# Layer 0's modulation loaded by halves of its columns, with h, the small columns and two half column tiles between the halves

**Trace summary.** How to read it: one execution, slowest core, us unless ns; L and a number is a source line. 1 busy time by engine, 2 the same in 40 slices (tenths; PEclk the granted TensorE clock), 3 DMA queues, 4 the chain that set the end, 5 groups by cost and what they waited for, 6 DMA issues and landing times.

```text
span 2750.8 us, 39500 instructions
## 1 busy us (share of the span) xinstructions
PE 2486.5 (90%) x14416; PEld 1958.2 (71%) x14416; DVE 1323.5 (48%) x1893; ACT 583.7 (21%) x1122; POOL 1322.0 (48%) x1012
## 2 busy tenths in 40 slices
PE   1498999898999999999978999999999999999994
PEld 1276777676777777778866777777677777777773
DVE  7725633765555554564233453265555554235344
ACT  0211210122222222231022021022322222333000
POOL 7165346333444444656635534633344444555774
PEclk9999999999999999999989999999999999999997
DMA  9646326421111113454323522531111111222521
GB/s 354 255 158 219 114 78 229 153 92 47 62 62 62 61 56 115 151 190 145 100 105 121 190 79 78 196 111 54 54 62 55 62 62 62 69 77 73 203 86 75
DMA packets 82912, 314.94 MB, mean 114 GB/s; under 512 B 9975, under 2 KB 10231, under 8 KB 76951
## 3 DMA queue, kind: packets, MB, share of 16 engines
q1 hardware_dynamic: 76608, 295.53, 30.9%
q10 hardware_dynamic: 6108, 16.83, 1.7%
HBM read 303.93 MB, written 8.39 MB: 114 GB/s over the span
## 4 chain that ended last, share of the span: by engine, by line
PE 75%; DVE 17%; ACT 2%; issue 2%; DVEq 1%; POOLq 1%; POOL 1%; ACTq 1%; DMA 0%; SPq 0%
PE bank L536 15%; PE bank L538 14%; PE bank L537 14%; DVE arena L1345 9%; DVE acc L1345 5%; PE bank L926 4%; PE bank L928 4%; PE bank L927 4%; PE bank L516 2%; PE bank L725 2%; PE bank L696 1%; DVE tiny L1345 1%; PE bank L509 1%; ACT arena L938 1%; PE bank L717 1%
## 5 line engine op out<-in xcount | busy, mean ns | idle before, releaser
L1297 POOL CAST w_hi<-ring 128x1024 fp32r<-128x1024 f32 (+1 forms) x328 | 351.8, 1072 | 1340.0 <-PE bank L538 1093.0
L1301 POOL TENSOR_TENSOR w_lo<-ring,w_hi 128x512 fp32r<-128x512 f32 (+1 forms) x648 | 904.6, 1416 | 48.0 <-issue 1.3
L536 PE MATMUL bank<-h_hi,w_hi 128*128 128x512 f32 x2048 | 879.0, 429 | 7.1 <-POOLq L1303 3.4
L538 PE MATMUL bank<-h_hi,w_lo 128*128 128x512 f32 x2048 | 807.8, 394 | 0.2 <-issue 0.2
L537 PE MATMUL bank<-h_lo,w_hi 128*128 128x512 f32 x2048 | 806.2, 394 | 0.0
L536 PEld LDWEIGHTS bank<-h_hi,w_hi 128*128 128x128 f32 x2048 | 390.1, 190 | 109.4 <-issue 31.9
L538 PEld LDWEIGHTS bank<-h_hi,w_lo 128*128 128x128 f32 x2048 | 388.5, 190 | 88.6
L537 PEld LDWEIGHTS bank<-h_lo,w_hi 128*128 128x128 f32 x2048 | 390.5, 191 | 79.4 <-issue 13.5
L938 ACT ACTIVATE arena<-bank 128x512 f32<-128x512 f32 (+4 forms) x348 | 164.6, 473 | 818.3 <-PE bank L538 256.1
L926 PE MATMUL bank<-w_hi,h_hi 128*128 128x512 f32 x512 | 203.6, 398 | 8.8 <-POOLq L1303 7.8
L928 PE MATMUL bank<-w_hi,h_lo 128*128 128x512 f32 x512 | 201.5, 393 | 0.0
(11 more groups left out here) (191 smaller groups left out, 2581.7 us busy)
## 6 DMA issues: line engine op xcount, KB each, us to landing
ring<-in_stream SPq DMA_DIRECT2D x352, 512.0 KB, 3.3
yT<-in_stream SPq DMA_DIRECT2D x128, 512.0 KB, 4.7
yT<-in_mod SPq DMA_DIRECT2D x32, 1024.0 KB, 6.9
arena<-in_x SPq DMA_DIRECT2D x1, 4096.0 KB, 16.1
arena<-in_x ACTq DMA_DIRECT2D x4, 1024.0 KB, 10.4
x_norm<-arena ACTq DMA_DIRECT2D x4, 1024.0 KB, 9.3
arena<-x_norm ACTq DMA_DIRECT2D x4, 1024.0 KB, 10.7
out<-arena SPq DMA_DIRECT2D x4, 1024.0 KB, 3.9
```

What stands on the lines that cost most here:

```text
L536: mm(PJ[b][:, :], hi, h_hi[:, k, :], start=(k == 0), stop=False)
L538: last = mm(PJ[b][:, :], lo, h_hi[:, k, :], start=False, stop=(k == KT - 1))
L1297: pool.tensor_copy(w_hi[:, par, 0:w], ring[:, slot, 0:w])
L1301: pool.tensor_tensor(w_lo[:, par, at], ring[:, slot, at], w_hi[:, par, at].bitcast(F32), ALU.subtract)
```

**Timings so far.**

- median of 3 runs: 2755.75 us (2751.17 to 2757.74)
- the profiled execution's own time: 2752.6 us
- its span: 2750.8 us
- PE busy: 2486.5 us, 90% of the span
- DVE busy: 1323.5 us, 48%
- ACT busy: 583.7 us, 21%
- POOL busy: 1322.0 us, 48%
- mean granted clock of TensorE, of full speed: 0.976
- moved by DMA: 314.94 MB, mean 114 GB/s
- loads of in_mod: 32 of 1024 KB each
- load of x: 4096 KB

**Computes.**

```python
c_act = jax.nn.silu(c)
for l in range(DEPTH):
    mod = c_act @ w_mod[l] + b_mod[l]
    shift, scale, gate = jnp.split(mod, 3, axis=-1)
    h = x * (1.0 + scale[:, None, :]) + shift[:, None, :]
    p = h @ w_in[l]
    ...                     # three kinds of attention heads on the columns of p
    y = jnp.concatenate([y_nsa, y_gdn, y_sb], axis=-1) @ w_out[l]
    x = _layernorm(DEEPNORM_ALPHA * x + (1.0 + gate[:, None, :]) * y, ln_g[l], ln_b[l])
```

**Modification.** Layer 0's modulation is loaded as two phases of 16 items. An item is two steps of k of one half of the columns (128 x 2 x 1024, as many bytes as before). Phase 0 gives the shift and scale of k = 0 to 7, phase 1 those of k = 8 to 15. In SP's order x comes behind ten items; two small columns and the first halves of tiles 0 and 1 come behind phase 0, and the rest of the small columns and the second halves behind ten items of phase 1. Between the phases PE does h and the small columns of k = 0 to 7 and the first halves of tiles 0 and 1; their second halves run behind the rest of h, one ahead of the gates' transposes and one behind them. DVE puts additions of phase 1 between its steps of h. The order of h and the half tiles is the same in layer 1. PE's loop over the groups is unrolled, and h's steps go through raw instead of arena 16 to 19.

```diff
+            load_mods(0, 10)
+            sp.wait_ge(S("act_ready"), 2)
+            sp.dma_start(xres, x[0].rearrange("(t p) n -> p t n", p=P)).then_inc(S("x_in"), 16)
+            load_mods(10, KT)
+            load_early(0, 0, NS)
+            load_mods(KT, KT + 10)
+            sp.dma_start(sm_all[:, :], small[0]).then_inc(S("small_in"), 16)
+            load_early(0, NS, EARLY)
+            load_mods(KT + 10, 2 * KT)
...
-            reduce_mod(acc0[0], 1)
-            pe.wait_ge(S("mod_copied"), 1)
-            reduce_mod(acc0[1], 2)
+            reduce_mod_0(0)
...
-                for k in range(KT + 3):
...
+                for k in range(KT // 2 + 3):
+                    transposed(k)
+                    if k >= 3:
+                        small_product(k - 3)
+                early_half(0, 0)
+                early_half(1, 0)
+                if l == 0:
+                    pe.wait_ge(S("mod_copied"), 1)
+                    reduce_mod_0(1)
+                for k in range(KT // 2 + 3, KT + 3):
                     if k < KT:
...
+                        transposed(k)
+                    small_product(k - 3)
+                early_half(0, 1)
                 if l == 0:
                     pe.wait_ge(S("mod_copied"), 2)
                 pe.wait_ge(S("small_copied"), l + 1)
...
                 last.then_inc(S("smallT_done"), 1)
+                early_half(1, 1)
                 pe.wait_ge(S("g_ready"), l + 1)
...
-                with pe.Fori(0, KVH) as g:
+                for g in range(KVH):
...
-                    load_tile(0)
-                    load_tile(1)
+                    if g:
+                        load_tile(0)
+                        load_tile(1)
...
-                    copy_group(0, v_raw[0])
+                    copy_tile(split_of_group(l, g) + 3, v_raw[0], 0)
...
+            dve.wait_ge(S("bmod_in"), 32)
+            add_mods_0(0, KT)
+            sync().then_inc(S("mod_sum"), 1)
+            add_mods_0(KT, KT + 2)
...
+                    take_mods_0(0)
+                    for phase in range(2):
+                        first = phase * (KT // 2)
+                        for k in range(first, first + KT // 2 + 2):
+                            if k < first + KT // 2:
+                                even(k)
+                            if k >= first + 2:
+                                low(k - 2)
+                            if phase == 0 and k % 2:
+                                add_mods_0(KT + 2 + k // 2, KT + 3 + k // 2)
+                        if phase == 0:
+                            add_mods_0(KT + 7, 2 * KT)
+                            sync().then_inc(S("mod_sum"), 1)
+                            take_mods_0(1)
```

More of the change, by code:

```diff
@@ L423, in side_place, with early, mod_item @@
             return at % NS, at // NS + g * (len(SIDE[l]) // NS)
+        EARLY = 2 * SMALL_HALVES
+        def early(p):
+            pair, odd = divmod(p, 2)
+            return ("small", pair // 2 * 2 + odd, 0) if pair % 2 == 0 else ("C", odd, pair // 2)
+        def mod_item(p):
+            phase, p = divmod(p, KT)
+            return phase, p // (KT // 2), p % (KT // 2) * 2
         turn_of_out = [(HALVES_AT[l] + LAYOUTS[l]["out"]) // NS for l in range(DEPTH)]
@@ L434, in _ @@
                 .then_inc(S("const_in"), 16)
[L436 to L441, removed]
-            for l in range(layers):
[L444 to L451, removed]
+            def load_mods(first, end):
[5 more added lines that the diff above has]
+                                     "a p n -> p a n")).then_inc(S(f"side_in{p % NS}"), 16)
@@ new lines, in load_early @@
+            def load_early(l, first, end):
+                for p in range(first, end):
+                    kind, i, half = early(p)
+                    slot = p % NS
+                    sp.wait_ge(S(f"raw_free{slot}"), HALVES_AT[l] // NS + p // NS + 1)
+                    if kind == "small":
+                        sp.dma_start(ring[:, slot, 0:4 * N_SMALL], small_cols[l, i]).then_inc(S(f"slot_in{slot}"), 16)
+                    else:
+                        sp.dma_start(ring[:, slot, :], stream[STREAM["C", l, 0, i, half]]).then_inc(S(f"slot_in{slot}"), 16)
@@ new lines, in _ @@
+            load_mods(0, 10)
[7 more added lines that the diff above has]
+            load_mods(KT + 10, 2 * KT)
+            for l in range(layers):
+                if l:
+                    load_early(l, 0, EARLY)
@@ L471, in _ @@
                     for j, item in enumerate(ORDER_C):
+                        if g == 0 and j < EARLY - SMALL_HALVES:
+                            continue
                         load(at["group"] + g * at["group_len"] + j, ("C", l, g, *item[1:]))
@@ L546, in lot_products, with reduce_mod_0 @@
                                 (i + 1) % 2, k0, k1)
+            def reduce_mod_0(phase):
+                pe.wait_ge(S("mod_sum"), phase + 1)
+                for part in range(2):
+                    for k in range(phase * (KT // 2), (phase + 1) * (KT // 2)):
+                        last = mm(MB[:, part * KT + k:part * KT + k + 1], acc0[part][:, k * P:(k + 1) * P], ones[:, 0:1],
+                                  start=True, stop=True)
+                last.then_inc(S("mod_done"), 1)
             def reduce_mod(sums, n):
@@ L566, in _ @@
                     pe.wait_ge(S("norm_dve"), 2 * l)
-                for k in range(KT + 3):
-                    if k < KT:
[L569 to L587, removed]
@@ new lines, in transposed, with small_product @@
+                def transposed(k):
+                    if k >= 4:
+                        pe.wait_ge(S(("h_even", "h_odd")[k % 2]), l * (KT // 2) + k // 2 - 1)
+                    for t in range(TT):
+                        last = tr(XT[k % 4][:, t * P:(t + 1) * P], xres[:, t, k * P:(k + 1) * P], ident)
+                    last.then_inc(S("xT_done"), 1)
+                def small_product(j):
+                    pe.wait_ge(S("h_ready"), l * KT + j + 1)
+                    piece, i = divmod(j, KT // SMALL_HALVES)
+                    if i == 0:
+                        pe.wait_ge(S("split_ready"), l * SPLITS + piece + piece // 2 * 2 + 1)
+                    hi, lo = (w[:, piece % 2, i * N_SMALL:(i + 1) * N_SMALL] for w in (w_hi, w_lo))
+                    o = OB[0:N_SMALL, :]
+                    mm(o, hi, h_hi[:, j, :], start=(j == 0), stop=False)
+                    mm(o, hi, h_lo[:, j, :], start=False, stop=False)
+                    last = mm(o, lo, h_hi[:, j, :], start=False, stop=(j == KT - 1))
+                    if i == KT // SMALL_HALVES - 1:
+                        last.then_inc(S("split_used"), 1)
@@ new lines, in early_half @@
+                def early_half(tile, half):
+                    if half == 0:
+                        pe.wait_ge(S("p_copied"), l * LAYER_TILES + tile)
+                    pe.wait_ge(S("split_ready"), l * SPLITS + 2 + tile + 4 * half + 1)
+                    for i in range(KT // 2):
+                        k = half * (KT // 2) + i
+                        hi, lo = (w[:, tile, i * P:(i + 1) * P] for w in (w_hi, w_lo))
+                        mm(PJ[tile][:, :], hi, h_hi[:, k, :], start=(k == 0), stop=False)
+                        mm(PJ[tile][:, :], hi, h_lo[:, k, :], start=False, stop=False)
+                        last = mm(PJ[tile][:, :], lo, h_hi[:, k, :], start=False, stop=(k == KT - 1))
+                    last.then_inc(S("split_used"), 1)
@@ L979, in _ @@
                             act.wait_ge(S("h_ready"), l * KT + k - 3)
-                        fn(A(16 + k % 4), XT[k % 4][:, :], ACT.Identity, scale=h_mod[:, 0, k:k + 1],
+                        fn(raw[:, k % 4, TAPS - 1:], XT[k % 4][:, :], ACT.Identity, scale=h_mod[:, 0, k:k + 1],
                            bias=h_mod[:, 1, k:k + 1]).then_inc(S("h_odd"), 1)
@@ L983, in _ @@
                         act.wait_ge(S("split_used"), after("split_used", l * SPLITS))
-                    fn(h_hi[:, k, :], A(16 + k % 4), ACT.Copy).then_inc(S("h_hi_ready"), 1)
-                act.wait_ge(S("split_used"), after("split_used", l * SPLITS + SMALL_HALVES))
+                    fn(h_hi[:, k, :], raw[:, k % 4, TAPS - 1:], ACT.Copy).then_inc(S("h_hi_ready"), 1)
+                act.wait_ge(S("split_used"), after("split_used", l * SPLITS + SMALL_HALVES + 2))
                 act.wait_ge(S("h_ready"), l * KT + KT)
@@ L1304, in split, with split_items @@
                 pool.sem_inc(S(f"raw_free{slot}"), 1)
-            def split_items(items, l, kind, n, more=0):
+            def split_items(items, l, kind, n, more=0, first=0):
                 done = 0
                 for p, item in enumerate(items):
-                    if item[0] == "C":
+                    if p < first:
+                        done += 1
+                    elif item[0] == "C":
                         slot, turn = place(l, kind, p, more)
@@ L1315, in _ @@
             for l in range(layers):
-                for i in range(SMALL_HALVES):
```

(46 more changed lines are left out.)

**Estimate beforehand.** Where the change acts, one stream was taken to bound the kernel: DMA, 0.99 busy at 389 GB/s. Layer 0's +16 us and layer 1's -5 us summed to +11 us, giving 2767 us, range 2750 to 2782.

**Outcome.** Run time went up by 0.61%.

| | before | after |
|---|---|---|
| median | 2751.17 us | 2771.36 us |
| ratio to before, 95% interval | | 1.0061 [1.0049, 1.0073] |
| the profiled execution's own time | 2752.6 us | 2771.36 us |
| its span | 2750.8 us | 2769.6 us |
| mean granted clock of TensorE | 0.976 | 0.971 |

The kernel became slower by 0.61% by this ratio; the two medians lie 20.2 us (0.73%) apart and the two profiled spans 18.8 us. The median before is here that of five runs; the first three alone had 2755.75 us. Two events cut the span into parts. One is the first matmul of the compression, which PE issues half a tile into tile 2 of a layer. The other is the first transpose of h in layer 1. Each number is the difference of two times in the trace.

A forecast was written before the change was run, and what follows sets the result against it.

The forecast's parts named there:

- The main cause: Layer 0's head: the second modulation sum ends near 146.5 us instead of 100.2, so tile 2 starts 16 us later.
- The Sin's end: Layer 0, Sin into rope_cs: ends near 55 us, holding x after the tenth tile near 31; DMA idle about 24 us.
- The sum in layer 0: Layer 0's second modulation sum: ends near 146.5 us instead of 100.2, through idle DMA, x, early weights and h.
- The reduction and its copies: Layer 0, ahead of tile 2: a reduction of 4.5 us, with tile 2 starting near 184 us.
- Half of h: Layer 0, behind the second sum: half of h remains, 14.5 us, then the two second half tiles, 11 us.
- The copy wait: Ahead of tile 2: ACT copies tile 0 only after the b_mod load, some 5 us behind the gate products.
- The step that failed: Layer 1: gate chain and part of h hide under the half tiles, less the copy wait, about 5 us saved.
- The other side: Layer 0: Sin ends as the tenth tile lands, 24 us idle DMA vanish, about 2743 us; faster by over 0.2%: 0.18.

**Why the prediction was right on the time, and where its steps missed.**

The forecast was 2767 us, slower by 11 us: 16 us lost in layer 0, 5 us saved in layer 1. Measured were 2771.36 us against 2751.17, a ratio of 1.0061 [1.0049, 1.0073]. The direction was right and the change too small: the medians lie 20.2 us apart, the profiled spans 18.8 us. That the time itself was only 4.4 us off is in part luck, since the forecast started from a median before of 2755.75 us and the one measured beside the changed kernel was 4.6 us lower. By the spans, layer 0's head lost 17.7 us where 16 were forecast, and layer 1's head saved nothing where 5 were.

**The main cause was forecast.** The kernel is slower since layer 0's modulation sum, on which the second half of h waits, ends near 142 us instead of 100.4, while the work from there to tile 2 shrinks only from 67.2 to 42 us. Two waits make the difference between a loss and a gain. SP issues in order and held x, and every item of 1 MB of modulation behind it, for ACT's Sin: between 36 and 47 us DMA was busy for 0.08 of the time and DVE then waited 15.60 us. And tile 2 waited 5.99 us in layer 0 and 5.86 us in layer 1 for ACT's copy of tile 0. With the angles moved out of x's place, so that x need not wait, DMA was fully busy in those 11 us and the kernel took 2762.47 us; with the copies of tiles 0 and 1 made earlier, 2761.39 us; with both, 2747.34 us, a ratio of 0.9981 [0.9971, 0.9991] to the kernel before. Of the kernels measured, the split by halves pays only where both are cut, and then by 0.19%.

**The Sin's end was missed.** The prediction had POOL slow beside DVE until 39 us and the Sin ending near 55 us, with 24 us of idle DMA. The Sin ended at 46.95 us and DMA was idle for 11 us. Before, most of the loss of running side by side fell on POOL's steps; after, most fell on DVE's additions. Grouped by form, the first ten items' additions (on acc and on arena) and POOL's steps on raw, after:

```profile
line engine op names shapes xcount | busy us, mean ns | idle before us <-releasers
L1419 DVE SCALAR_TENSOR_TENSOR acc<-yT,cact,acc 128x1024 f32<-128x1024 f32 x16 | 26.8, 1678 | 5.8 <-DMA arena<-in_b_mod 4.6
L1344 POOL TENSOR_SCALAR raw<-raw 32x512 f32<-32x512 f32 x10 | 18.7, 1868 | 1.6 <-issue 1.6
L1419 DVE SCALAR_TENSOR_TENSOR arena<-yT,cact,arena 128x1024 f32<-128x1024 f32 x4 | 6.7, 1670 | 0.3
```

The same additions with little of POOL beside them (2.76 us of its work), 62.4 to 78.9 us, after:

```profile
L1419 DVE SCALAR_TENSOR_TENSOR arena<-yT,cact,arena 128x1024 f32<-128x1024 f32 x12 | 15.4, 1285 | 16.5 <-DMA yT<-in_mod 15.6
```

And before, 11.7 to 57.2 us:

```profile
L1345 DVE SCALAR_TENSOR_TENSOR acc<-yT,cact,acc 128x2048 f32<-128x2048 f32 x16 | 41.0, 2564 | 9.2 <-DMA arena<-in_b_mod 5.0 <-issue 4.2
L1273 POOL TENSOR_SCALAR raw<-raw 32x512 f32<-32x512 f32 x10 | 26.6, 2664 | 1.6 <-issue 1.6
```

A half addition took 1678 ns beside POOL and 1285 ns with little of POOL, while POOL's steps on raw fell from a mean of 2664 to 1868 ns. The tenth item was therefore added at 46.9 us, not at 39: an earlier Sin and slower additions both shorten the stretch in which DMA stood, from the 24 us forecast to 11. The Trainium skill, "GPSIMD Engine Reference", section Key points, states that POOL shares its SBUF interfaces with VectorE and contends with VectorE instructions that have two SBUF inputs. The additions read two such tensors, and the trace agrees, with the 1678 against 1285 ns above for an addition and, before, 2.47 against 1.48 us for a POOL step.

**The sum in layer 0 came out by errors that cancel.** The second sum was forecast near 146.5 us and reduced from 142.18 us on. The forecast's own terms (24 us of idle DMA, 10.8 for x, 5 for weights and 9.5 for h, behind 100.2) add up to 149.5 us, and only from there do its later terms reach the 184 us that it gave for tile 2. The second half's additions took 63.1 us instead of 43.2 before: 9.9 us of DVE's work on h lie among them, as forecast (9.5), two waits for DMA of 2.07 and 2.36 us, and additions slowed beside POOL's splits. The reduction and its copies were put at 4.5 us and took 7.8 (142.18 to 149.94): it has two groups of 16 matmuls, each about 3.5 us. The forecast took two reductions to stand behind the last addition before, but the trace of that kernel shows the first one done long ago, and the one that was left as long as the new one:

```profile
57.78 6.96 PE L552 MATMUL bank<-cst,acc 128*128 128x1 f32 x32 [57.78 <-DVEq L1379]
...
100.78 6.99 PE L552 MATMUL bank<-cst,arena 128*128 128x1 f32 x32 [36.04 <-DVE modT L1345]
```

Half of h was put at 14.5 us and took 15.4: TensorE had waited 18.19 us for the sum, and its granted clock was 0.50 from 142 to 156 us, against 1.00 in h before; whether that made the 0.9 us was not tried. Tile 2 was forecast near 184 us and started at 183.82.

**The copy wait was sized about right, and its tail was left out.** It was put at 5 us and took 5.99 us. Behind it TensorE ran near 1.2 GHz, the lower of its two levels (granted clock 0.52 from 183.8 to 187.2 us, matmuls of 0.63 us; then 1.00 and 0.40 us). With the two copies made earlier, the first matmul of the compression (half a tile into tile 2) came 5.1 us sooner, the first matmul of tile 2 took 0.49 us instead of 0.79, and the stretch from there to layer 1 was 2.0 us shorter.

**The step that failed is layer 1.** It was to save 5 us, since the gate chain and part of h would hide under the half tiles. Layer 1's head, from its first transpose of h to the first compression, took 65.9 us before and after. The half tiles stand in the middle of h, and PE, busy with them, makes no transposes; only three had been made ahead. DVE, which makes h's even columns and its low parts, ran dry. Its timeline in layer 1, after:

```profile
1465.79 0.81 DVE L1419 TENSOR_SCALAR raw<-bank,h_mod 128x512 f32<-128x512 f32 x1 [0.63 <-PE bank L612]
1466.70 3.18 DVE L1419 TENSOR_TENSOR h_lo<-raw,h_hi 128x512 fp32r<-128x512 f32 x2
1478.95 0.81 DVE L1419 TENSOR_SCALAR raw<-bank,h_mod 128x512 f32<-128x512 f32 x1 [9.08 <-PE bank L612]
1479.85 1.48 DVE L1419 TENSOR_TENSOR h_lo<-raw,h_hi 128x512 fp32r<-128x512 f32 x2
```

It waited 9.08 us for transposes, under half tiles that took 10.9 us of PE (1466.29 to 1477.18). So these half tiles hid almost nothing: DVE's last step of h came 39.2 us behind the first transpose instead of 29.0, later by 10.2 us for 10.9 us of half tiles. The two second half tiles did cover the gate chain, and tile 2 started 1.8 us sooner than before in spite of the copy wait of 5.86 us, which ends at its first matmul; the slow matmuls behind that wait took this back (7.4 us from tile 2 to the first compression instead of 5.5):

```profile
1507.76 0.80 PE L567 MATMUL bank<-h_hi,w_hi 128*128 128x512 f32 x1 [5.86 <-ACT arena L1008]
```

With the early copies alone the head took 60.6 us: 5.3 us were saved once that wait was gone, where the forecast had 5 us left with the wait in place. That the half tiles in the middle of h hid almost nothing is read from the trace; no run put them elsewhere.

**The other side was priced too high.** If the Sin had ended in time, 24 us were to be had and the kernel would take 2743 us. With the angles apart it took 2762.47 us, 8.9 us less than the changed kernel, as only 11 us of DMA time had been idle. 2747.34 us came only with that and the early copies together.

**What to carry to other kernels.**

Ahead of moving a load forward in a queue that issues in order, look at what that load itself waits for: everything behind it waits as well. What the wait cost here was about the stretch in which DMA stood: 11 us of it, and the second sum came 12.7 us sooner without it. Place a large load where its reader still has a backlog of loaded items; here, with no wait for the Sin in its way, the load of 4 MB left a wait of 3.83 us behind ten items and, together with the first weights, one of 11.28 us behind sixteen. Where work is put into a gap of another engine's chain, see whether that chain is fed by the engine that now works: PE's half tiles in the middle of layer 1's h left DVE without transposes for 9.08 us.

**What the runs showed of the hardware that was not expected.**

DVE and POOL did not share the loss of their contention evenly, and cutting DVE's additions in two turned it round. With additions of 128x2048 (mean 2564 ns, and 2.35 us where POOL did nothing) POOL's steps on raw took 2664 ns on average; with additions of 128x1024 they took 1868 ns, and two additions together 3356 ns instead of 2570 ns with little of POOL. Why the cut favours POOL was not tried.
